# Order of small work in a two-layer hybrid diffusion trunk on one core: two panel copies, one weight tile, two Sqrt calls, one gate load and one residual moved or dropped

### What is the reference?

```python
def reference(...):
    for l in range(DEPTH):                      # 2
        mp = modulation(c_ctx, ada_w[l], ada_b[l])   # silu(cond) @ ada_w + ada_b, 6 parts of 1024
        ms = modulation(c, ada_w[l], ada_b[l])
        ...
        hp = modulate(xp, mp[0], mp[1])
        if l % 2 == 0: yp = even_mixer(hp, ...)
        else:          yp, ckv, kpe = odd_mixer_context(hp, ...)   # attention + real 2-D DFT
        xp = post_norm(xp, yp, mp[2], ln_g[l, 0], ln_b[l, 0])      # LayerNorm(ALPHA * x + gate * y)
        hp = modulate(xp, mp[3], mp[4])
        if l % 2 == 0: fp = swiglu(hp, ffn_w_gate[i], ffn_w_up[i], ffn_w_down[i])
        else:          fp = moe_swiglu(hp, moe_router[i], moe_w_gate[i], moe_w_up[i], moe_w_down[i])
        xp = post_norm(xp, fp, mp[5], ln_g[l, 1], ln_b[l, 1])
        ...                                     # the latents (xs, ms) in the same way
```

### What does the change do?

1. `ada_stage(12)`, which stood ahead of the five low parts of the latents on VectorE, moves behind them, right ahead of `ada_cols(12)`. `ada_stage(13)`, which stood ahead of the two copies to GT, moves behind them, right ahead of `ada_cols(13)`.
2. Two activations of one column, Sqrt of a constant, are dropped on ScalarE: one ahead of panel 10, one ahead of the last LayerNorm.
3. In the last item ScalarE and VectorE split four down tiles ahead of the hidden values' high and low part, not three.
4. The gate rows of the last LayerNorm are loaded by GpSimd's queue behind its item loop, not by SyncE's queue behind the last weight tile.
5. In the tail `summed(0)` stands ahead of `before_last(2)` on VectorE.

```diff
@@ SyncE
             for b in range(EB):
                 expert_down(e_last(more, b), e, EB + b)
 
-            sp.wait_ge(stored, 16 * 2 * DEPTH)
-            sp.wait_ge(xe_done, more + 2)
-            sp.dma_start(GB[:, :, :], gate_rows[1, 2:4, :].partition_broadcast(P)).then_inc(gates_back, 16)
             sp.wait_ge(sums_room, 1)
             sp.wait_ge(y_stored, more * 16)
             for g in range(NG):
@@ GpSimd
             with pool.Fori(0, more) as j:
                 fetch(j + 2, j * 2 + 1)
                 add_rows(j, j * 2 + 2)
+            pool.wait_ge(gate_passed, more * 2 + 1)
+            pool.wait_ge(xe_done, more + 2)
+            passed()
+            pool.wait_ge(stored, 16 * 2 * DEPTH)
+            pool.dma_start(GB[:, :, :], gate_rows[1, 2:4, :].partition_broadcast(P)).then_inc(gates_back, 16)
             pool.wait_ge(y_got[NG - 1], 16)
             pool.dma_start(LG[:, :], ln_g[1, 1].partition_broadcast(P)).then_inc(lnp_in, 16)
@@ ScalarE
             high(FF_LAST, FF_LAST_USED)
-            nc.scalar.activation(SM[:, 23:24], cst("eps"), ACT.Sqrt)
             ada_stage(10)
@@ ScalarE
-            for c in range(3):
+            for c in range(4):
                 expert_high(e_last(more, c), "d")
             h_high(more * 2 + 1)
-            for c in range(3, EB):
+            for c in range(4, EB):
                 expert_high(e_last(more, c), "d")
-            nc.scalar.activation(SM[:, 23:24], cst("eps"), ACT.Sqrt)
             for g in range(NG):
                 squares(g, NG + g, WR[:, 1, 0:D])
@@ VectorE
-            ada_stage(12)
             for q in range(5):
                 dve.wait_ge(odt_a, q + 1)
                 if q < 3:
...
                 ins.then_inc(latent_lo, 1)
-            ada_cols(12)
+            ada([12])
@@ VectorE
                 V.tensor_copy(FT[:, j, :], PS[:, 4 + j, 0:TOK]).then_inc(ft, 1)
-            ada_stage(13)
             for j in range(2):
                 dve.wait_ge(f3_ps, j + 1)
                 V.tensor_copy(GT[:, j, :], PS[:, j, 0:TOK]).then_inc(gt if j == 0 else o_ready, 1)
-            ada_cols(13)
+            ada([13])
             ada_fold(3, 14, 0, 4)
@@ VectorE
-            for c in range(3):
+            for c in range(4):
                 expert_low(e_last(more, c), "d")
             V.tensor_copy(ROWW[:, 2, :], ROWW[:, 1, :]).then_inc(sums_room, 1)
             h_low(more * 2 + 1)
-            expert_low(e_last(more, 3), "d")
             dve.wait_ge(sums_room, 1)
@@ VectorE
+            summed(0)
             before_last(2)
-            summed(0)
             summed(1)
```

### What does the profiler show before the change?

The page is one execution under the profiler, slowest core; times in us unless marked ns, Lnnn a source line. Parts: engine busy times, 40 slices in busy tenths (PEclk is TensorE's granted clock), DMA queues, the critical chain, the costliest instruction groups (busy, mean ns, idle before and its releaser), DMA issues.

```text
span 1425.2 us, 19217 instructions
## 1 busy us (share of the span) xinstructions
PE 1363.7 (96%) x6617; PEld 1086.0 (76%) x6618; DVE 871.3 (61%) x1131; ACT 655.0 (46%) x722; POOL 113.3 (8%) x119
## 2 busy tenths in 40 slices
PE   5999999999999999899999999999999999999994
PEld 2555469999999746666448888888888888888883
DVE  1101474424234425543247888989889899888988
ACT  0101042324232412222116577777777678677772
POOL 0500005000000140000000001001010000101000
PEclk8999999999999999988998999999999999999997
DMA  9975574433423747112117799999999999999993
GB/s 367 356 292 218 221 255 149 146 119 112 153 88 103 257 166 275 47 31 103 60 42 284 270 336 345 379 386 372 373 374 373 355 384 386 365 369 372 369 368 156
DMA packets 138798, 362.60 MB, mean 254 GB/s; under 512 B 14403, under 2 KB 48422, under 8 KB 138246
## 3 DMA queue, kind: packets, MB, share of 16 engines
q1 hardware_dynamic: 132512, 339.06, 64.2%
q0 software_dynamic: 5968, 22.91, 5.1%
q10 hardware_dynamic: 278, 0.10, 0.0%
HBM read 351.34 MB, written 10.68 MB: 254 GB/s over the span
## 4 chain that ended last, share of the span: by engine, by line
PE 85%; DVE 6%; DMA 4%; issue 3%; ACT 2%; SPq 0%; DVEq 0%; ACTq 0%
PE ps L1859 19%; PE ps L1861 19%; PE ps L1860 19%; PE ps L1824 7%; PE ps L1761 6%; DMA sb_expert_raw<-in_moe_w_up 3%; PE ps L1951 3%; PE ps L1721 3%; DVE sb_expert_w L1488 2%; PE ps L2052 1%; PE ps L1695 1%; DMA sb_ring<-in_ada_w 1%; PE ps L2048 1%; PE ps L2173 1%; PE ps L2069 1%
## 5 line engine op out<-in xcount | busy, mean ns | idle before, releaser
L1488 DVE TENSOR_TENSOR sb_expert_w<-sb_expert_raw,sb_expert_w 128x1792 fp32r<-128x1792 f32 (+1 forms) x300 | 480.8, 1649 | 48.7 <-ACT sb_expert_w L983 45.1
L983 ACT CAST sb_expert_w<-sb_expert_raw 128x1792 fp32r<-128x1792 f32 (+1 forms) x300 | 411.2, 1397 | 125.2 <-DMA sb_expert_raw<-in_moe_w_up 85.8
L1859 PE MATMUL ps<-sb_expert_w,sb_expert_x 128*128 128x448 f32 x640 | 238.5, 373 | 2.7 <-DVE sb_expert_x L1551 2.0
L1860 PE MATMUL ps<-sb_expert_w,sb_expert_x 128*128 128x448 f32 x640 | 235.8, 368 | 0.0
L1861 PE MATMUL ps<-sb_expert_w,sb_expert_x 128*128 128x448 f32 x640 | 235.6, 368 | 0.0
L1859 PEld LDWEIGHTS ps<-sb_expert_w,sb_expert_x 128*128 128x128 f32 x640 | 121.3, 190 | 14.9 <-DVE sb_expert_w L1488 2.2
L1861 PEld LDWEIGHTS ps<-sb_expert_w,sb_expert_x 128*128 128x128 f32 x640 | 121.2, 189 | 11.0
L1860 PEld LDWEIGHTS ps<-sb_expert_w,sb_expert_x 128*128 128x128 f32 x640 | 121.2, 189 | 10.1
L1859 PE MATMUL ps<-sb_split_acts,sb_split_weights 128*128 128x384 f32 x352 | 118.5, 337 | 0.4 <-issue 0.4
L1861 PE MATMUL ps<-sb_split_acts,sb_split_weights 128*128 128x384 f32 x352 | 118.5, 337 | 0.0
L1860 PE MATMUL ps<-sb_split_acts,sb_split_weights 128*128 128x384 f32 x352 | 118.5, 337 | 0.0
(11 more groups left out here) (296 smaller groups left out, 1827.4 us busy)
## 6 DMA issues: line engine op xcount, KB each, us to landing
sb_expert_raw<-in_moe_w_gate SPq DMA_DIRECT2D x160, 448.0 KB, 7.0
sb_expert_raw<-in_moe_w_up SPq DMA_DIRECT2D x160, 448.0 KB, 8.0
sb_expert_raw<-in_moe_w_down SPq DMA_DIRECT2D x140, 512.0 KB, 5.3
sb_ring<-in_ada_w SPq DMA_DIRECT2D x14, 3072.0 KB, 16.9
sb_ring<-in_ffn_w_gate SPq DMA_DIRECT2D x44, 256.0 KB, 3.7
sb_ring<-in_ffn_w_up SPq DMA_DIRECT2D x44, 256.0 KB, 4.5
sb_ring<-in_ffn_w_down SPq DMA_DIRECT2D x22, 512.0 KB, 6.4
sb_ring<-in_ev_w_in SPq DMA_DIRECT2D x4, 2048.0 KB, 14.7
```

Of the source, the lines that this page charges most:

```text
L983: nc.scalar.copy(EWS[r][:, 0, 0:w], ERAW[:, r, 0:w]).then_inc(e_hi, 1)
L1488: V.tensor_tensor(EWS[r][:, 1, 0:w], ERAW[:, r, 0:w], EWS[r][:, 0, 0:w].bitcast(F32), ALU.subtract)\
L1859: first = mm(out, lh, rh, start=start, stop=False)
L1860: mm(out, lh, rl, start=False, stop=False)
```

### How fast was the old version?

| | |
|---|---|
| time, median of 3 (lowest to highest) | 1427.15 us (1427.03 to 1432.16) |
| profiled execution: time, span | 1427.03 us, 1425.2 us |
| busy: TensorE, VectorE, ScalarE, GpSimd | 96%, 61%, 46%, 8% |
| chain that ended last: TensorE, VectorE, DMA, issue, ScalarE | 85%, 6%, 4%, 3%, 2% |
| DMA, mean over the span | 254 GB/s |
| one down-weight tile (512 KB), median from issue to landing | 5.3 us |
| table load of ScalarE at L906 and at L1046 | 1283 ns each |

### What happened to the run time?

The kernel now needs 0.55% more time.

The changed kernel took 1435.82 us (median of 9 runs, 1431.64 to 1437.19) against 1427.03 us of the kernel before (9 runs, 1423.92 to 1432.16): ratio 1.0055, 95% interval 1.0041 to 1.0070, which is 7.9 us (5.9 to 10.0). The profiled execution took 1435.72 us, its span is 1433.8 us against 1425.2 us.

A forecast was written before the change was run, and what follows sets the result against it. TensorE is busy 96% of the span, so its added waits and VectorE's gapless tail count. Terms 2.8 + 1.8 + 1.2 + 0.85 + 0.1 = 6.7 us, less a little in the expert loop: 1433.5 us, range 1429.5 to 1437.5.

The forecast's parts named there:

- Panel 12: At panel 12, copies behind the low parts end near 546.9, and only then TensorE does 1.94 us of once-hidden turns: plus 2.8 us.
- Panel 13: At panel 13, the last GT copy and two panel copies come first, so turns start near 563.5: plus 1.8 us.
- The last item: In the last item, gate rows make the fourth down tile 1 to 2 us late; hidden values wait: plus 1.2 us (0 to 2.5).
- The tail: At the end, one-hot matmuls end near 1406.3 but VectorE is free at 1405.4, without the third residual to fill it: plus 0.85 us.
- The dropped Sqrt calls: On ScalarE, wherever the Sqrt table loads fall, they meet slack of about 1.2 us: plus 0.1 us.
- the expert loop might give a delay back: In the expert loop, which waits for DMA, the phase shifts: a little less than the summed loss, no size given.
- The strongest way to the other side: Last item runs 1 us sooner, later transfers absorb the panel delays: no loss or a gain, 1426.5 us; faster given 0.03.

### Why was the prediction right, and where its terms were off?

The prediction said 1433.5 us, a loss of 6.7 us, made of waits of TensorE at two panels, a late weight tile in the last item, and a gap in the tail. The kernel lost 7.9 us (5.9 to 10.0). The direction and the waits that were forecast held; several terms had the wrong size, and one cost, the lower clock of TensorE behind the waits, was not in the sum. Read in the traces, the terms below add up to 10.5 us, more than the kernel lost; that the total came so close to the forecast is in part luck.

The main cause of the loss is that both modulation panels' copies out of PSUM were put behind other work of VectorE. That moved the panels' turns, small products of TensorE that need the copies, out of a time in which they had been hidden, and TensorE stood still ahead of them: 3.81 us instead of 1.04 us at panel 12, and 1.67 us instead of no wait at panel 13. With only these two moves made the kernel was 5.9 us slower (ratio 1.0041, 1.0023 to 1.0059), and in its trace the stretch from the product of panel 12 to the router grew from 211.2 to 217.9 us. Panel 12 moved alone made the kernel slower by ratio 1.0028, panel 13 alone by 1.0023.

- Panel 12, where TensorE was to wait for the copies with its turns behind the wait, forecast at 2.8 us: 3.36 us. The wait grew from 1.04 to 3.81 us, 2.8 us as forecast. What was missed is that the turns behind it ran slower, 2.69 us instead of 1.94 us: the granted clock was 0.50 through them, the level of 1.2 GHz, where in the kernel before it fell only while they ran (0.73 from 544 to 546 us). 0.2 us came back behind them. The Trainium skill, "TensorE: Matmul & The Clock Gate", section "Part 1: The HAM clock gate", says that the array's clock is at 1.2 GHz by default and at 2.4 GHz only after recent activity. The trace agrees, with a granted clock of 0.50 behind the wait of 3.81 us.
- Panel 13, whose turns had run without a wait and were to start later, forecast at 1.8 us: 1.87 us up to the first product of the attention's weight pairs, as forecast, and then 1.56 us more. The sum treated the wait as all that it costs. But TensorE waited 1.67 us, did 1.47 us of twelve tiny products and waited 0.26 us (as before), and the pair products then began at a granted clock of about 0.5, 0.69 us for the first instead of 0.44 us. With the copies of panel 13 alone moved this was there, with those of panel 12 alone it was not.
- The last item, where the fourth down tile was to land late with the hidden values behind its split, forecast at 1.2 us (0 to 2.5): TensorE's wait for the hidden values grew by 2.42 us in the changed kernel, from 2.20 to 4.62 us, near the upper end, and the whole last down product took 2.8 us more, the rest being products at the lower clock. The mechanism was the forecast one. With four tiles ahead of the hidden values but the gate rows behind the weights, the wait stayed at 2.20 us; with the gate rows moved but three tiles ahead, it stayed at 2.20 us too; with both it was 4.62 and 5.90 us in two kernels. The fourth tile landed 7.79 us behind its issue; in the kernel before, where its own landing is not in the trace, the median of such tiles is 5.3 us and the next one landed after 5.15 us. The last tile of the stream landed 6.95 to 8.97 us behind its issue in the three kernels with the gate rows on GpSimd's queue, and 5.5 to 5.8 us in the five without. The Trainium skill, "DMA: Bandwidth & Descriptors", section "Queues, rings and completion order", says that each DMA engine takes its queues in turn, a packet at a time. The late tile fits that, as 1 MB on GpSimd's queue ran beside the 512 KB tile.
- The tail, forecast at 0.85 us: VectorE waited 0.95 us for the first group's one-hot products, while the third group's residual, which used to fill that time, stood behind it. From the last one-hot product to the end the kernel before took 15.4 us and the changed one 16.4 us, and 16.4 us too with the panel copies put back.
- The dropped Sqrt calls, forecast at 0.1 us: ScalarE's table load, which these calls had brought forward, now went in between Square and Sqrt of the first group. In the LayerNorm behind panel 10 that cost VectorE 0.15 us of waiting, in the last one nothing.

Timeline of the changed kernel at the first of these loads:

```profile
487.04 1.28 ACT L818 ACT_TABLE_LOAD   x1
...
488.33 0.30 ACT L818 ACTIVATE sb_small<-sb_small,sb_constants 128x1 f32<-128x1 f32 x1
...
488.73 0.16 DVE L1128 RECIPROCAL sb_small<-sb_small 128x1 f32<-128x1 f32 x1 [0.15 <-ACT sb_small L818]
```

The load put the Sqrt off by 1.28 us, but VectorE had the third residual and panel work to do until 488.57.

The forecast also took a little off because the expert loop might give a delay back. The loop of the changed kernel was indeed shorter than that of the kernel before, by 3.4 us from router to last item (627.4 against 630.8 us). But over eight kernels with the same loop that stretch ran from 627.4 to 633.3 us, and only its two extremes were in the order of lateness, so it was not shown to be more than scatter. The strongest way to the other side, that later transfers absorb the panels' whole delay, did not happen: with the panel copies alone moved the kernel was 5.9 us slower (3.3 to 8.4).

What stays open is the share of the rest. With the panel copies put back and the other four parts left in, the kernel came out at ratio 1.0004 (0.9987 to 1.0021), at most 3.0 us slower, though its one trace shows a stretch from the last item to the end that is 5.3 us longer, and the late tile and the tail together are 3.7 us in the trace of the changed kernel. The difference between the whole change (7.9 us) and the panels alone (5.9 us) says 2 us, with an uncertainty of some 3 us. How often the tile is as late as in the two traces was not measured.

### What carries over to other kernels?

Before an operation is moved behind another on one engine, look for who else waits for it. A copy out of PSUM that small products of TensorE need is worth doing early, while TensorE waits for something else. Done behind other work of its engine, it adds its own time and that of the products. Count a new wait of TensorE together with what follows: here one that put the next large products off by 1.9 us cost another 1.6 us at half clock. And a transfer moved to another queue is not free because its issuer is idle: beside 1 MB of gate rows a 512 KB weight tile took 7.79 us to land, and ScalarE, which had it next in program order, stood still for 4.22 us of them.

### What was not expected of the hardware?

The clock also differs between executions where the code does not. In the attention's score and value products the kernel before has this (view by stretches; the last three columns are the granted clock, DMA share and GB/s):

```profile
610.00:616.00 6.00, 6.00 (x16) 3.40 (x17) 2.47 (x9) 1.66 (x6) 0.00 (x0) 0.50 0.24 63
616.00:622.00 6.00, 5.57 (x23) 3.45 (x21) 2.44 (x11) 1.87 (x6) 0.00 (x0) 0.67 0.01 3
```

and the kernel with the panel copies put back and the rest of the change left in, at the same place within 0.2 us, this:

```profile
610.00:616.00 6.00, 6.00 (x25) 3.71 (x23) 3.10 (x13) 2.49 (x9) 0.00 (x0) 0.74 0.22 63
616.00:622.00 6.00, 5.08 (x32) 3.80 (x32) 2.96 (x11) 3.74 (x7) 0.00 (x0) 1.00 0.01 3
```

From VectorE's low part of the third pair's weights to that of the fourth it took 33.7 us in six of the eight kernels' traces and 30.5 us in two, with the same code: 3.2 us, and the granted clock is what differs. Such a step, together with the expert loop's spread of 5.9 us (627.4 to 633.3), is as large as the effects looked for, so that single spans of these kernels are not comparable, and stretches between the same two instructions are. Which phase an execution falls into was not tested.

The two table loads that the dropped calls moved took 1.28 us each, and the Sqrt began 0.01 us behind their end (487.04 to 488.32, then 488.33; 1416.70 to 1417.98, then 1417.99). Beyond the 1.28 us no cost of a load was seen.
